# ScalarE instead of VectorE squares and sums the attention heads' outputs in a transformer trunk kernel

**Profiler page.** The page is one execution under the profiler, slowest core; times in us unless marked ns, Lnnn a source line. Parts: engine busy times, 40 slices in busy tenths (PEclk is TensorE's granted clock), DMA queues, the critical chain, the costliest instruction groups (busy, mean ns, idle before and its releaser), DMA issues.

```text
span 1320.9 us, 20378 instructions; the slowest of 8 cores (1272.5 to 1320.9 us)
## 1 busy us (share of the span) xinstructions
PE 1035.2 (78%) x7133; PEld 543.4 (41%) x7133; DVE 527.1 (40%) x873; ACT 603.6 (46%) x968; POOL 241.6 (18%) x282
## 2 busy tenths in 40 slices
PE   2999999988888888777998989616888888898300
PEld 1454445444455555543443335313444444444100
DVE  1443433344443433435554347751222222222255
ACT  2465888665667667643445743202323323333100
POOL 1011000000000000000000000133555555554100
PEclk9899999999989889888999889758989999999755
DMA  8594996777699999999759301169583674766498
GB/s 211 119 212 62 115 127 107 114 109 135 91 153 121 132 121 118 133 112 131 85 65 109 51 17 65 48 199 318 207 321 130 216 252 127 238 210 226 142 330 335
DMA packets 51713, 201.88 MB, mean 153 GB/s; under 512 B 16637, under 2 KB 17437, under 8 KB 39584
## 3 DMA queue, kind: packets, MB, share of 16 engines
q0 software_dynamic: 35728, 149.24, 59.4%
q1 hardware_dynamic: 13248, 42.50, 11.1%
q10 hardware_dynamic: 2640, 8.85, 1.7%
HBM read 332.92 MB, written 88.34 MB: 319 GB/s over the span
## 4 chain that ended last, share of the span: by engine, by line
PE 63%; DMA 12%; DVE 9%; issue 6%; ACT 4%; another core or an unknown queue 3%; POOL 0%; SPq 0%; DVEq 0%; ACTq 0%; POOLq 0%
PE ps L1034 9%; PE ps L806 8%; PE ps L920 8%; PE ps L897 6%; PE ps L1058 6%; DMA mixT<-yrows 5%; PE ps L779 4%; PE ps L945 4%; DMA et<-hrows,idxt 3%; PE ps L873 3%; PE ps L868 3%; DMA big<-x 2%; DVE sq L1361 2%; DMA big<-wvp 2%
## 5 line engine op out<-in xcount | busy, mean ns | idle before, releaser
L1137 ACT ACTIVATE et<-ps 128x1024 bf16<-128x1024 f32 x240 | 209.7, 896 | 106.3 <-PE ps L873 48.1
L897 PE MATMUL ps<-big,et 128*128 128x129 bf16 x1632 | 138.5, 226 | 27.5 <-DVE aux L1342 26.3
L920 PE MATMUL ps<-wrall,mixT 128*128 128x512 bf16 x512 | 122.8, 394 | 11.4 <-DVE big L1376 7.5
L897 PEld LDWEIGHTS ps<-big,et 128*128 128x128 bf16 x1632 | 103.7, 100 | 61.3 <-issue 60.0
L806 PE MATMUL ps<-mixT,wrall 128*128 128x512 bf16 x512 | 122.2, 383 | 1.5 <-DVE big L1315 1.5
L1198 ACT ACTIVATE rs<-ps 128x1024 bf16<-128x1024 bf16 x47 | 48.1, 1024 | 138.5 <-PE ps L1019 106.8
L1075 ACT ACTIVATE et<-big 128x1024 bf16<-128x1024 f32 x50 | 52.7, 1055 | 112.1 <-DVE big L1376 94.3
L1315 DVE SCALAR_TENSOR_TENSOR big<-ps,par_sb,rs 128x512 bf16<-128x512 f32 x64 | 48.0, 751 | 82.2 <-ACT rs L1125 82.1
L920 PEld LDWEIGHTS ps<-wrall,mixT 128*128 128x128 bf16 x512 | 50.3, 101 | 73.0 <-issue 20.7
L1540 DVE COPY bt<-ps 128x512 bf16<-128x512 bf16 x47 | 19.9, 424 | 147.8 <-PE ps L1042 89.0
L806 PEld LDWEIGHTS ps<-mixT,wrall 128*128 128x128 bf16 x512 | 50.2, 99 | 61.3 <-issue 4.2
(11 more groups left out here) (224 smaller groups left out, 1745.5 us busy)
## 6 DMA issues: line engine op xcount, KB each, us to landing
wgu<-w_exp POOLq DMA_DIRECT2D x32, 1024.0 KB, 19.7
big<-x SPq DMA_DIRECT2D x32, 512.0 KB, 13.7
wdn<-w_exp POOLq DMA_DIRECT2D x16, 1024.0 KB, 20.2
mixT<-yrows SPq DMA_DIRECT2D x32, 512.0 KB, 13.7
out<-big ACTq DMA_DIRECT2D x16, 512.0 KB, 8.5
wrall<-wqk POOLq DMA_DIRECT2D x16, 256.0 KB, 9.2
hrows<-aux SPq DMA_DIRECT2D x16, 256.0 KB, 2.0
wrall<-w_ckv POOLq DMA_DIRECT2D x3, 1024.0 KB, 11.2
```

The lines of the kernel that those rows point to most:

```text
L897: m = e.matmul(acc(c, t), lhsT=et[:, c, (i - i0) * 128:(i - i0 + 1) * 128], rhs=vaug[:, j, PAIRS[p][c], 0:129], start=(j == 0 and (t == 0 ...
L920: i = e.matmul(ps[u % ring], lhsT=mixT[:, c, t * 128:(t + 1) * 128], rhs=wsl[:, c, :], start=(c == 0), stop=(c == 7))
L1137: e.activation(out=et[:, :, 0:ncol], in_=psS[k % 2][:, :, 0:ncol], func=AF.Exp).then_inc(exp_done.at(p, n), 1)
```

**Timings so far.**

- measured time: 1366.95 us, median of 3 runs (1314.96 to 1382.3)
- the profiled execution: 1322.8 us, span 1320.9 us (slowest of 8 cores, 1272.5 to 1320.9)
- TensorE matmul busy: 1035.2 us, 78%
- ScalarE busy: 603.6 us, 46%
- VectorE busy: 527.1 us, 40%
- chain of waits: TensorE 63%, DMA 12%, VectorE 9%, issue 6%, ScalarE 4%
- granted TensorE clock, mean: 0.917 of full speed on the profiled core

**Reference program.**

```python
def rms_norm(x, g):
    xf = x.astype(jnp.float32)
    y = xf * lax.rsqrt(jnp.mean(xf * xf, axis=-1, keepdims=True) + EPS)
    return (y * g.astype(jnp.float32)).astype(x.dtype)
...
    # differential attention, 4 heads: two softmax maps each
    attn = probs[:, :, 0] - lam * probs[:, :, 1]
    ...
    return rms_norm(o, subln_g) * (1.0 - lam_init)
...
    # forgetting attention (FoX), 4 heads: logits plus a decay
    ...
    return rms_norm(o, out_g)
...
    x = x + mixed @ w_out[l]
```

**Patch.** For each head group of 512 queries ScalarE runs 4 squares (differential) or 8 (FoX) of 128 x 128, each with an accumulated sum into one column of hss, as the first part of its "R". They wait for the end of the division (FoX) or of the difference (differential). VectorE's one multiplication and one reduction of 128 x 512 or 128 x 1024 at the end of "O" go. A wait of ScalarE on its own last square stands ahead of the logarithm.

```diff
             elif st[0] == "R":
                 _, p, I = st
                 nh = len(heads(p))
-                ac.wait_ge(head_v, head_v.no((p, I), "ss"))
+                if p < FOX:
+                    ac.wait_ge(acc_out, acc_out.no(p, I, 3))
+                else:
+                    ac.wait_ge(head_v, head_v.no((p, I), "sub"))
+                for n in range(4 * nh):
+                    i = e.activation(out=rsa[:, 128 * n:128 * (n + 1)], in_=oF[:, 128 * n:128 * (n + 1)], func=AF.Square, accum_out=hss[:, n:n + 1])
+                i.then_inc(head_root.at("ss", p, I), 1)
+                ac.wait_ge(head_root, head_root.no("ss", p, I))
                 g = group_no[p, I]
...
                 if p >= FOX:
                     e.scalar_tensor_tensor(out=oF[:, 0:512], in0=oF[:, 512:1024], scalar=lams[:, 5:6], in1=oF[:, 0:512], op0=ALU.mult, op1=ALU.add).then_inc(head_v.at(g, "sub"), 1)
-                    after("sub")
-                w = 512 * nh
-                e.tensor_tensor(out=rsa[:, 0:w], in0=oF[:, 0:w], in1=oF[:, 0:w], op=ALU.mult).then_inc(head_v.at(g, "sq"), 1)
-                after("sq")
-                e.tensor_reduce(out=hss[:, 0:4 * nh], in_=rsa[:, 0:w].rearrange("p (t n) -> p t n", n=128), axis=AX.X, op=ALU.add).then_inc(head_v.at(g, "ss"), 1)
-                after("ss")
             elif st[0] == "R":
                 _, p, I = st
                 dv.wait_ge(head_root, head_root.no(p, I))
```

**Predicted.** TensorE was taken to set the attention's pace, waiting at each group's end behind a chain through ScalarE. Terms of 37 plus 5 less 9 gave +33 us over the profiled 1322.8, so 1355 us, range 1332 to 1400.

**Outcome.** Run time went up by 4.5%.

The change took the kernel from a median of 1340.95 us (4 runs, 1314.27 to 1382.3) to 1388.25 us (4 runs, 1373.12 to 1413.53). The ratio is 1.0449, with a 95% interval of 1.0404 to 1.0494. In some executions of either kernel the cores of one die run at a lower granted clock and take some per cent longer; the ratio leaves these out. The profiled execution took 1373.12 us, against 1322.8 us before.

A forecast was written before the change was run, and what follows sets the result against it.

The forecast's parts named there:

- longer chains: Attention group ends: scaling, transposes and exps move by nearly 1.25 us a differential group, 2.3 a FoX group; 37 us.
- a lower clock: FoX groups in the attention: TensorE may run at half clock after longer waits, as where a pass ends; 5 us added.
- given back at the attention's end: Attention's end: a longer attention leaves a shorter backlog of the last loads of x; 9 us taken off.
- The last group's wait: Attention's last group: even, because its VectorE work had been exposed; left out of the 15 differential groups counted.
- The removed VectorE work: Group ends in the attention: about 1.4 us a differential group and 2.4 us a FoX group, claimed hidden.
- A square's cost: ScalarE's queue just ahead of the root: 0.27 us a square of 128 columns, its sum's 0.19 us read partly overlapped.
- the new wait: ScalarE, added to the squares' cost in each group: 0.15 us.

**Why the prediction had the direction right and the size wrong.**

The prediction was +33 us, 2.4% over the profiled 1322.8 us before, as a sum of 37 us for longer chains, 5 us for a lower clock, and 9 us given back at the attention's end. Measured, the mean span of the eight cores rose by 57.5 us (1293.9 to 1351.4), and the ratio of the times is 1.0449, with an interval of 1.0404 to 1.0494. The measured median of 1388.25 us lies inside the predicted range of 1332 to 1400 by luck: the range was wide because the times before spread, not because a term of the sum was thought unsure.

- **The main cause: the squares stand on the chain that TensorE waits for.** ScalarE works through its list in order; ahead of each group's root (a logarithm and an exponential that give one over the root) it now has 4 or 8 squares, each with a read of its sum, which hold the root back by 1.42 us in a differential group (forecast 1.25) and 2.59 us in a FoX group (2.3). VectorE's scaling, TensorE's transposes and the next scores move by nearly as much. TensorE's idle time in the attention (stage length less matmul time, mean of the cores) rose by 18.1 us in the stretch of the FoX passes, which holds the waits of seven of the 8 FoX groups, 2.6 us each, and by 20.3 us in that of the differential passes, which holds the eighth's and those of the differential groups, some 1.2 us each for 15 of the 16. The last group's wait did not grow (6.3 us before, 6.1 after on one core), as forecast. That is 38.4 us, where 37 were forecast. The proof that it is the position, not the work: with the same squares behind the root the kernel took 1.0022 times as long as before (0.9992 to 1.0052), and with the squares left out on both engines, so that the outputs are not normalised by their own sums, 0.9971.
- **The removed VectorE work was hidden**, as forecast. With neither engine squaring and summing, the kernel was between 0.6% faster and as fast as before, though VectorE had 42 us less to do.
- **The step that failed was the size of the clock's share.** The prediction put 5 us on it: it had read half clock only at the start of a pass, and allowed a little for the same in FoX groups. Measured: the same matmuls took 14.7 us longer in the FoX passes (103.6 to 118.3) and 9.9 us longer in the differential ones (169.8 to 179.7), 24.6 us in all; the granted clock of the FoX passes fell from 0.98 to 0.85 of full, mean of the cores. The rows show it: soon behind a wait of 3.51 us two matmuls of 512 columns took 1.06 us where they take 0.59 at the full level of 2.4 GHz; behind the 0.92 us that the kernel before, and the kernel with the squares behind the root, wait in the same place they took 0.59. On one core matmuls at the lower level of 1.2 GHz stood behind the waits of two of the eight FoX groups before, both where the next pass starts, and behind all eight after; in the differential passes behind five of eight waits of 2.20 us. That the waits are what lowers the clock is read from these rows and from two runs: the attention's matmul time, 273.4 us before and 298.0 after, was 273.7 with the squares behind the root and 275.0 without squares. No run made the waits longer by other means. The Trainium skill says on its page "TensorE: Matmul & The Clock Gate" (What's actually happening) that "the default state is throttled, and activity releases the throttle". The trace agrees in that the lower level followed on waits of TensorE, with 1.06 us against 0.59.
- **A square's cost was about right.** The prediction took 0.27 us a square and 0.15 us for the new wait. In the trace a square of 128 columns took 0.30 us and the read of its sum 0.19, overlapped so that the pairs followed each other every 0.29; the new wait cost 0.15 (the last read ended at 288.29, the logarithm began at 288.44). The Trainium skill's page "ScalarE: Activation LUTs" (What ACT_TABLE_LOAD costs) gives 186 ns and 0.833 ns a column for an activation with immediate scale and bias, which is an estimate of 293 ns here; the trace, with 300 ns, agrees.
- **What the attention's end gave back came out right, in part by luck.** The stage behind the attention took 8.9 us less (253.3 to 244.4), where 9 were forecast for a shorter wait for x. That wait is gone: before, TensorE stood 6.3 us behind the last rows of x, mean of the cores, and the stage's idle time fell by 5.9. The other 3.0 us are shorter matmuls (234.5 to 231.5 us) at a clock of 0.96 instead of 0.95, which the forecast did not have. As for the wait, in a longer attention the DMA share of the differential passes fell from 1.00 to 0.70 on one core, so that the loads land in time.
- **The sum.** 38.4 + 24.6 - 8.9 is 54.1 of the 57.5 us. The other 3.4 lie ahead of the attention (0.5) and in the expert stage (2.9), where the cores of one execution differ by more than that; what moves them was not tried.

The FoX passes carry more than half: with ScalarE squaring there alone the kernel took 1.029 times as long as before. With all squares in place but the transposes two steps later it took 1.0174 times as long: the wait at the transposes went, and a wait of 34 us for late exps came in its place. So the new order of ScalarE's list delays two things, the scaling and the next exps; TensorE pays for the later of the two.

**What to carry to other kernels.**

Before work moves from an engine with time to spare to another, look at what stands behind it in the new engine's list: here ScalarE was under half busy, and 39 us of work cost 57.5 us on the mean core, since every piece stood ahead of the one small result that VectorE and then TensorE waited for. Put such work behind the result that others wait for, or keep it on the engine where it is hidden. Price a longer wait of TensorE twice: by the wait, and by the matmuls that run at half clock behind it, here another 24.6 us on 38.4.

**What was not expected of the hardware.**

The clock does not always fall in the wait. Behind one wait of 3.51 us the transposes and the first scores ran at the full rate (two matmuls of 512 columns in 0.59 us, at 291.94), and only the matmuls from about 292.5 to 295.5 us ran at half (1.05 and 1.06 us, at 292.97 and 293.81). Behind another wait of the same length, at 368.63, the transposes themselves already took 1.01 us instead of 0.61; and of eight waits of 2.20 us in the differential passes three were followed by no slow matmul at all. So the cost of one wait cannot be read from the first matmul behind it; the matmul time of the whole stage shows it. And a sum on ScalarE is not free: each accumulated sum is an instruction of its own of 0.19 us, so that eight squares of 128 columns took 2.44 us of ScalarE, about as long as VectorE had taken for the whole (1.23 and 1.22 us for 1024 columns).
